# Attention rounds of a streaming encoder step: softmax maxima issued two units ahead and exponentials one unit ahead

## The diff under test

DVE issues the maximum of unit i+2 behind the normalisation of unit i; ACT issues the exponential of unit i+1 behind the copy of unit i-1; PE issues scores i+2, transposes i, values i-1. New keys go to rounds 1 to 5 (from 1, 2, 4, 6, 8), the gated sums to round 7 (from 10), the heads' sums to rounds 11, 15 and 19 (from 16, 16 and 19), and one reciprocal of 576 elements goes in four quarters in place of two halves. The DVE's five `gated` steps stand ahead of the first normalisation.

```diff
--- before.py
+++ after.py
@@ -124,7 +124,7 @@
 SLOTS_FROM = WEIGH_AT + 2
 DOTS_TO += [NG] * NB
 SLOTS_TO = [min(NG, NG * max(0, c - SLOTS_FROM + 1) // (2 * NB - 1 - SLOTS_FROM)) for c in range(2 * NB)]
-NEW_AT = (1, 2, 4, 6, 8)
+NEW_AT = (1, 2, 3, 4, 5)
 assert DOTS_TO[WEIGH_AT - 1] == NG and SLOTS_TO[-2] == NG
 
 
@@ -817,27 +817,28 @@
             pe.wait_ge(s["vte"], NT)
             scores(0)
             scores(1)
-            turned(0)
-            pe.wait_ge(s["bt"], NT)
-            for i, (h, t) in enumerate(units):
+            for i in range(len(units) + 1):
                 if i + 2 < len(units):
                     scores(i + 2)
+                if i == 1:
+                    pe.wait_ge(s["bt"], NT)
+                if i < len(units):
+                    turned(i)
+                if i >= 1:
+                    values(i - 1)
                 if i in NEW_AT:
                     new_keys(NEW_AT.index(i))
-                if i == 10:
+                if i == 7:
                     pe.wait_ge(s["ote"], NT)
                     pe.wait_ge(s["sqb"], GH)
                     column_sums(6, z, range(Z_GV, Z_GV + GH)).then_inc(s["rowsB"], 1)
-                elif i == 16:
+                elif i == 11:
                     pe.wait_ge(s["rowr"], 1)
-                    for h in range(2):
-                        head_sums(h)
+                    head_sums(0)
+                elif i == 15:
+                    head_sums(1)
                 elif i == 19:
                     head_sums(2)
-                if i + 1 < len(units):
-                    turned(i + 1)
-                values(i)
-            pe.wait_ge(s["ote"], NT)
 
             head_sums(HEADS - 1).then_inc(s["rowsB"], 1)
             pe.wait_ge(s["rowr"], 2)
@@ -1115,8 +1116,10 @@
 
 
             units = [(h, t) for h in range(HEADS) for t in range(NT)]
-            for i, (h, t) in enumerate(units):
-                t0, n = TILES[t]
+            def unit_exp(i):
+
+                h, t = units[i]
+                n = TILES[t][1]
                 act.wait_ge(s["mx"], i + 1)
                 if i >= 2:
                     act.wait_ge(s["pt"], i - 1)
@@ -1130,8 +1133,11 @@
                     ins = f(prob[0:n, i % 2, 0:PAST + DEC], ps[0:n, i % 2, 0:PAST + DEC], ACT.Exp,
                             bias=negmax[0:n, i:i + 1], scale=SCALE, accum_out=rowsum[0:n, i:i + 1])
                 ins.then_inc(s["ex"], 1)
-                if i - 1 in NEW_AT:
-                    new_keys(NEW_AT.index(i - 1))
+
+            def unit_probs(i):
+
+                h, t = units[i]
+                n = TILES[t][1]
                 act.wait_ge(s["pt"], i + 1)
                 if i >= 2:
                     act.wait_ge(s["pv"], i - 1)
@@ -1141,9 +1147,18 @@
                     f(probT[:, i % 2, 0:2, 0:n], ps[:, 2 + i % 2, 0:2 * P].rearrange("p (j n) -> p j n", n=P)[:, :, 0:n])
                     ins = f(probT[0:DEC, i % 2, 2, 0:n], ps[0:DEC, 2 + i % 2, 2 * P:2 * P + n])
                 ins.then_inc(s["pte"], 1)
+
+            unit_exp(0)
+            for i in range(len(units)):
+                if i >= 1:
+                    unit_probs(i - 1)
+                if i + 1 < len(units):
+                    unit_exp(i + 1)
+                if i - 1 in NEW_AT:
+                    new_keys(NEW_AT.index(i - 1))
                 if 2 <= i < 2 + GH:
                     gated_squares(i - 2)
-                if i == 12:
+                if i == 9:
                     act.wait_ge(s["rowr"], 1)
                     f(rows[:, 1], rows[:, 1], ACT.Sqrt).then_inc(s["std"], 1)
                 if i >= len(units) - GH:
@@ -1154,6 +1169,7 @@
                     f(act_hi[:, HEADS + g], tmp[:, HEADS + g]).then_inc(s["mhi"], 1)
                 if i >= NT + 2 and (i - 2) % NT == 0:
                     head_squares((i - 2) // NT - 1)
+            unit_probs(len(units) - 1)
             head_squares(HEADS - 1)
 
             act.wait_ge(s["rowr"], 2)
@@ -1503,23 +1519,24 @@
 
             gated(0)
             gated(1)
+            unit_max(0)
+            gated(2)
+            unit_max(1)
+            gated(3)
+            gated(4)
             for i in range(len(units)):
-                unit_max(i)
-                if i == 0:
-                    gated(2)
-                    gated(3)
-                elif i == 1:
-                    gated(4)
                 unit_norm(i)
                 if i >= 2:
                     head_out(i - 2)
-                if i == 12:
+                if i + 2 < len(units):
+                    unit_max(i + 2)
+                if i == 8:
                     dve.wait_ge(s["rowsB"], 1)
                     v.tensor_scalar(row(1), pair(6), 1.0 / (HEADS * VH), EPS, ALU.mult, ALU.add).then_inc(s["rowr"], 1)
-                if i in (13, 14):
+                if 10 <= i < 14:
                     dve.wait_ge(s["std"], 4)
-                    c0, c1 = HALVES[i - 13]
-                    step(v.reciprocal(rows[:, 1, c0:c1], rows[:, 1, c0:c1]))
+                    quarter = slice((i - 10) * T // 4, (i - 9) * T // 4)
+                    step(v.reciprocal(rows[:, 1, quarter], rows[:, 1, quarter]))
                 if 15 <= i < 15 + GH:
                     g = i - 15
                     v.scalar_tensor_tensor(tmp[:, HEADS + g], tmp[:, HEADS + g], vec("g_out_b", g), rows[:, 1],
```

## The program it belongs to

```python
def attend(args):                      # 4 heads, blocks of 128 queries
    qb, qpb = args
    s = jnp.einsum('bqhd,bkhd->bhqk', qb, k).astype(jnp.float32) * scale
    mask = (qpb // CHUNK)[:, None] >= k_chunk[None, :]
    s = jnp.where(mask[None, None], s, NEG)
    p = jax.nn.softmax(s, axis=-1).astype(v.dtype)
    return jnp.einsum('bhqk,bkhd->bqhd', p, v)
...
b_out, v_rows = _gmlp_mixer(gu, gv, g_v, b_v, w_s, b_s)
mix = jnp.concatenate([_rms_norm(a_out, g_out_a), _rms_norm(b_out, g_out_b)], axis=-1) @ w_o
...
f = _peer(h2, w_pq, sub_keys, peer_u, peer_v)    # the long part behind it
```

## The kernel as it stood

| | |
|---|---|
| median of three runs | 1892.46 us (1890.06 to 1899.5) |
| the profiled execution | 1897.4 us, its span 1895.3 us |
| busy over the span | PE 1806.7, DVE 1441.3, ACT 812.0, POOL 570.1 us |
| chain that ended last | PE 83%, DVE 7%, ACT 4%, issue 2%, DMA 2% |
| first scores start | 253.23 us |
| last head's squares start | 352.18 us |

### Profiler output for the unedited kernel

The page is one execution under the profiler, slowest core; times in us unless marked ns, Lnnn a source line. Parts: engine busy times, 40 slices in busy tenths (PEclk is TensorE's granted clock), DMA queues, the critical chain, the costliest instruction groups (busy, mean ns, idle before and its releaser), DMA issues.

```text
span 1895.3 us, 27407 instructions
## 1 busy us (share of the span) xinstructions
PE 1806.7 (95%) x10155; PEld 1679.4 (89%) x10155; DVE 1441.3 (76%) x2713; ACT 812.0 (43%) x1389; POOL 570.1 (30%) x404
## 2 busy tenths in 40 slices
PE   7899988898999999999999999999999999999994
PEld 1799745494999999999999999999999999999993
DVE  3586544435689998999898888857888888888886
ACT  2322243314322333378677669933333333333331
POOL 1224100101331133333433444442333333333332
PEclk9899986798999999999999999999999999999997
DMA  7442100323222799999999999999999999999972
GB/s 274 161 173 99 64 14 6 108 71 100 90 67 76 205 306 303 312 305 326 302 320 309 313 342 338 337 397 347 358 353 369 365 350 359 371 352 353 368 255 82
DMA packets 195455, 473.79 MB, mean 250 GB/s; under 512 B 16672, under 2 KB 102704, under 8 KB 195072
## 3 DMA queue, kind: packets, MB, share of 16 engines
q1 hardware_dynamic: 147088, 296.17, 44.7%
q0 software_dynamic: 48240, 175.95, 26.5%
HBM read 413.87 MB, written 57.75 MB: 249 GB/s over the span
## 4 chain that ended last, share of the span: by engine, by line
PE 83%; DVE 7%; ACT 4%; issue 2%; DMA 2%; POOL 1%; SPq 0%; POOLq 0%; ACTq 0%; DVEq 0%
PE ps L578 82%; ACT one_j L987 1%; DVE gath L1749 1%; DMA ada_w<-ada 1%; DVE one_j L1729 1%; ACT w_hi L987 1%; ACT prob L987 0%; DVE w_lo L1624 0%; PE ps L794 0%; DMA gath<-peer_u,routed 0%; ACT piece L987 0%; POOL act_lo L513 0%; ACT act_hi L987 0%; DVE stats L1815 0%; PE ps L616 0%
## 5 line engine op out<-in xcount | busy, mean ns | idle before, releaser
L987 ACT ACTIVATE w_hi<-w_raw 128x1024 fp32r<-128x1024 f32 (+1 forms) x303 | 319.4, 1055 | 658.4 <-PE ps L578 648.0
L578 PE MATMUL ps<-act_hi,w_hi 128*128 128x416 f32 (+1 forms) x1752 | 585.1, 334 | 12.3 <-issue 4.3
L578 PE MATMUL ps<-act_hi,w_lo 128*128 128x416 f32 (+1 forms) x1752 | 575.4, 328 | 0.0
L578 PE MATMUL ps<-act_lo,w_hi 128*128 128x416 f32 (+1 forms) x1752 | 575.4, 328 | 0.0
L1624 DVE TENSOR_TENSOR w_lo<-w_raw,w_hi 128x1024 fp32r<-128x1024 f32 x256 | 313.3, 1225 | 176.0 <-ACT w_hi L987 172.2
L566 POOL DMA_INDIRECT gath<-peer_u,routed x160 | 241.7, 1510 | 432.9 <-DVE act_v L1749 344.6
L578 PE MATMUL ps<-ga_hi,w_hi 128*128 128x416 f32 x1024 | 358.9, 350 | 0.0
L578 PE MATMUL ps<-ga_lo,w_hi 128*128 128x416 f32 x1024 | 358.8, 350 | 0.0
L578 PE MATMUL ps<-ga_hi,w_lo 128*128 128x416 f32 x1024 | 358.7, 350 | 0.0
L578 PEld LDWEIGHTS ps<-act_hi,w_hi 128*128 128x128 f32 x1752 | 332.2, 190 | 15.7 <-issue 4.3
L578 PEld LDWEIGHTS ps<-act_lo,w_hi 128*128 128x128 f32 x1752 | 332.6, 190 | 1.1
(11 more groups left out here) (250 smaller groups left out, 1801.4 us busy)
## 6 DMA issues: line engine op xcount, KB each, us to landing
w_raw<-peer_uT SPq DMA_DIRECT2D x128, 512.0 KB
w_raw<-peer_v SPq DMA_DIRECT2D x128, 512.0 KB
early_activations<-e_out SPq DMA_DIRECT2D x128, 208.0 KB
dense_gates<-piece SPq DMA_DIRECT2D x26, 1024.0 KB
a_in<-early_activations SPq DMA_DIRECT2D x128, 208.0 KB, 5.6
g_in<-dense_gates SPq DMA_DIRECT2D x32, 832.0 KB
w_raw<-w_in SPq DMA_DIRECT2D x17, 512.0 KB
ada_w<-ada SPq DMA_DIRECT2D x16, 512.0 KB, 16.8
```

Source lines behind the costliest of these rows:

```text
L578: return nc.tensor.matmul(out, lhsT, rhs, start=start, stop=stop)
L987: return nc.scalar.activation(out, in_, func, **kw)
```

## Forecast, written ahead of the run

TensorE was taken to bound the attention stage nearly throughout: 57 us of work at clock 0.83 takes 69 us, plus 8 us of waits gives 77 in place of 99. So 1892.5 - 22 = 1870 us, range 1860 to 1883 us.

## On the chip

The edit saved 1.2% of the run time.

The kernel with the change took 1871.26 us (median of 4 runs, 1870.93 to 1872.08) where the kernel before took 1891.26 us (1889.7 to 1899.5). The ratio is 0.9882, with a 95% interval of 0.9854 to 0.9909: 1.2% faster, some 20 to 22 us. The new kernel is also steadier, with a spread of 1.2 us where that of before is 9.8 us.

What follows compares the result with a forecast made beforehand.

Steps and rivals of the forecast that it cites:

- What bounds the stage: Attention stage, 99.0 us: 57 us of TensorE work at full clock, stretched by 20 us standing still and a 0.72 clock.
- The ring of waits within one unit: Attention stage: VectorE waits for the exponential (34.5 us), TensorE for VectorE, ScalarE for transposes (40.8 us); the change removes this.
- 8 us of waits stay: Attention stage after the change: 8 us of waiting left, from the start, the table loads and the light units.
- Fewer gaps, fewer low stretches of the clock, mean 0.83: TensorE's clock in the attention stage: low stretches follow gaps, so the mean rises from 0.72 to 0.83; work takes 69 us.
- The gain counts in full: Behind the attention stage: everything hangs on its end and is TensorE's own chain, so all 22 us reach the kernel's time.
- The time: Whole kernel: 1892.5 - 22 = 1870 us, with a chance of 0.87 for faster by over 0.5%.
- The slower ending: Attention stage: dense TensorE at clock 0.55 takes 104 us plus 8 us of waits, kernel 1905 us; chance of slower 0.04.

## Review

### Why the prediction was right

Each step as the prediction put it, and what the runs showed:

- **What bounds the stage.** It said that the 99 us of the attention stage are set by 57 us of TensorE's work at full clock, stretched by 20 us of waits and by a mean granted clock of 0.72. It holds: the same work, 67.51 x 0.84 = 56.7 us, stands after the change in a stage of 76.9 us, with 9.4 us of waits and a clock of 0.84.
- **The ring of waits within one unit, as the main cause.** Exponential, normalisation, transposes and copy of one unit had followed each other with ScalarE and VectorE standing idle for each other. With the new order of rounds alone, side work in its old rounds, TensorE's idle time in the stage fell from 20.0 to 7.8 us and the kernel took 1874.1 us, 0.97% less than before, of the 1.18% that the whole change brings. That order is the main cause of the measured gain. One part of the step was put too strongly: it said that each round would need only what others finished a round earlier, but transposes i still wait for VectorE's normalisation in the same round i, which is 7.8 of the 9.4 us of idle time that stayed.
- **8 us of waits stay.** 9.4 us stayed. The longest, 2.53 us, lies where it was expected, at the start, where five gated steps stand ahead of the first normalisation. The wait there is not new: it was 2.93 us before the change.
- **Fewer gaps, fewer low stretches of the clock, mean 0.83.** It was 0.84. The direction was argued from the trace of before; the size was picked, and that it came out to 0.01 is in part luck: the new order alone had 0.81 at 7.8 us of idle time, the new kernel with its first gap filled 0.95 at 8.5 us, and the old order with the side work moved 0.85 at 20.8 us, so the clock is no function of idle time. That it answers to the gaps is shown by filling them. With products put into the waits of the kernel before, nothing else changed, the clock rose from 0.72 to 0.93, and the kernel was 0.17% faster with 16 us more work in it. With the first gap of the new kernel filled, its clock was 1.00 in the 50 us behind the gap, where 16.6 us had run at 0.50, and it took 1866.8 us in place of 1871.3. Which gap brings a fall is not settled: with the new order alone the clock stood at 0.50 from 256 us for 20 us, where only 0.47 us of idle time lay just ahead. The Trainium skill, page "TensorE: Matmul & The Clock Gate", section "HAM oscillation — how this bites in real kernels", tells of a matmul kernel that waits some 3 to 5 us for a transfer in each step of its loop, falls back to the half clock there and starts the next products at it. The traces here agree on the order of events, a wait and then products at half clock; but the longest wait at the start of the new kernel's stage was 2.53 us, shorter than those of that kernel, and the measurement decides.
- **The gain counts in full.** What follows the stage took 1538 to 1543 us in every kernel tried, with stages from 71 to 110 us; it holds to within those 5 us.
- **The time.** 22 us less was forecast, 1870 us. The medians differ by 20.0 us (1871.26 us), the ratio of 0.9882 is 22 us. The 99 us of the stage came from an execution of 1897.4 us, and the 22 us were taken off a median of 1892.5 us; that this mixture fitted so closely is luck too.

What the prediction did not see:

- It gave the moved side work no term of its own. Moved alone, new keys, gated sums and heads' sums made the kernel 0.35% faster (1885.7 us), with as much idle time as before (20.8 us) but a clock of 0.85. With the side work in its old rounds the new order had a clock of 0.81 in place of 0.84, so the forecast mean of 0.83 held that share without naming it. Why these rounds are kinder to the clock was not settled.
- It took the change as one. Under TensorE's new order, VectorE's maxima two units ahead and ScalarE's exponentials one unit ahead bring the full gain only together. With VectorE's rounds as before the kernel took 1883.0 us, ScalarE waiting 40.9 us for maxima; with ScalarE's rounds as before it took 1904.9 us, slower than the old kernel, since TensorE's scores then waited for an exponential behind a copy behind the transposes of the unit before.
- The slower ending that it named, 1905 us by a dense TensorE at a clock of 0.55, came in no run. Stretches of a dense TensorE at half clock there are (16.6 us without idle time in the new kernel), but over the stage every kernel with less idle time than before had a higher clock, 0.78 to 0.95 against 0.72, and the kernel that did take 1904.9 us had more idle time (22.8 us) at 0.66.

### What to carry to other kernels

In a pipeline over several engines, write down for each engine's round what it needs and from which round of the others. The order pays by each need that it makes a round old, and half of such a shift can be worse than none: here it cost 0.5% where the whole brings 1.2%. Where TensorE bounds a stage, count its waits twice, once for the time itself and once for the clock behind them; here the two were about 11 us each in the two profiled executions, of which that of before was 5 to 6 us over its median. A gap that can't be closed may be worth filling with work whose result nobody reads, which gave 4.4 us for two products (1866.8 against 1871.3 us).

### What the runs showed of the hardware that had not been expected

- Added work on TensorE made a kernel faster: 16 us of products in the waits, 3 us less time (1889.2 against 1892.5 us).
- In the new kernel, behind a gap of 2.53 us, with one of 0.47 us shortly ahead of it, came 16.6 us at half clock; with 0.61 us left of the longer one, and the shorter one as it was, there was none up to 310 us. With the new order alone the clock was at 0.50 for 20 us from 256 us on, right behind a gap of 0.47 us and ahead of any longer one in the stage.
- The kernel before spread over 7 to 11 us in each set of runs and the kernel after over 1.2 us, although the work is the same; the one with ScalarE's rounds put back, and a clock of 0.66, spread over 13.6 us.
- A switch between the tables of exponential and square root held ScalarE for 1.3 us. In the kernel after:

```profile
294.63 0.19 ACT L988 ACTIVATION_READ_ACCUMULATOR prob<-ps,negmax 64x1 f32 x1
294.84 1.28 ACT L988 ACT_TABLE_LOAD   x1
296.13 0.69 ACT L988 ACTIVATE rows<-rows 128x576 f32<-128x576 f32 x1
296.84 0.38 ACT L988 ACTIVATE probT<-ps 128x128 f32<-128x128 f32 x2
297.24 1.28 ACT L988 ACT_TABLE_LOAD   x1
298.54 0.42 ACT L988 ACTIVATE prob<-ps,negmax 64x192 f32<-64x192 f32 x1
```

From the end of the last activation (294.63 + 0.19 = 294.82, 296.84 + 0.38 = 297.22) to the start of the next, each switch takes 1.3 us. The Trainium skill, page "ScalarE: Activation LUTs", section "What ACT_TABLE_LOAD costs", has 1283 ns for the load, which agrees, and some 1380 ns of drain beside it, 2.66 us in all, which these rows don't show. The measurement decides: 1.3 us a switch here.
